# A new order of projection groups, and the even block's low-rank path and key inside the inverse's steps

## What was changed

The groups projected during odd blocks come in a new order, with one of the value tiles first. The load of a block's input is split into two halves with a semaphore each, and the wait for the later half stands where its rows are first used. The first fill before the inverse has seven slots, not six. In an odd block (next block even) the low-rank products run after the second inverse step, into banks 4 and 7, which the output projection uses after them; the key's norm runs before the state is first read. ScalarE's and VectorE's work for the next block is reordered to match. In even blocks that order stays.

```diff
-            GROUPS = ([(0, 2, 0), (2, 2, 1), (10, 1, 0), (11, 1, 1), (13, 4, 0)],
+            GROUPS = ([(10, 1, 0), (0, 2, 1), (2, 2, 0), (11, 1, 1), (13, 4, 0)],
                       [(12, 1, 0), (4, 2, 1), (6, 2, 0), (8, 2, 1), (13, 4, 0)])
...
-                    sp.dma_start(xT[:, :, par, :], rows_of(xt, n)).then_inc(xT_loaded[par], 16)
+                    for h in range(2):
+                        k = slice(h * KH, (h + 1) * KH)
+                        sp.dma_start(xT[:, k, par, :], rows_of(xt, n)[:, k]).then_inc(xT_loaded[par][h], 16)
...
                                 if seg is None:
-                                    pe.wait_ge(xT_loaded[1 - par], (n + 1 - (1 - par)) * 8 + 16)
+                                    pe.wait_ge(xT_loaded[1 - par][0], (n + par) * 8 + 16)
...
+                    if gr == 0 and q == 0 and k0 == KH and not prologue and seg is None:
+                        pe.wait_ge(xT_loaded[1 - par][1], (n + par) * 8 + 16)
...
-                def low_rank(pb):
+                def low_rank(pb, banks=(2, 3)):
...
-                def out_half(h):
+                def out_half(h, shared=False):
                     pv.wait(y2_ready, 1)
+                    if shared:
+                        nx.wait(e_ready, NP * (h + 1))
...
                     for i in range(STEPS - 1):
                         step(i)
                         fill(3 if i < LV else 2)
+                        if i == 1:
+                            early()
                         if i in (2, 3):
                             other(i - 2)
...
-                    fill(6)
+                    fill(7)
                     s.wait(bt_ready, 2)
-                    inverses(fill, (lambda h: None) if first else out_half, first)
+                    ahead_of = ahead and par == 1
+                    inverses(fill, (lambda: low_rank(0, (4, 7))) if ahead_of else (lambda: None),
+                             (lambda h: None) if first else (lambda h: out_half(h, ahead_of)), first)
+                    if ahead_of:
+                        key_norm()
                     from_state(0, first)
-                    if ahead:
-                        low_rank(1 - par)
+                    if ahead and not ahead_of:
+                        low_rank(1)
                     solve(0)
                     fill(2, halves=True)
                     state_and_output(0, first)
                     fill(2, halves=True)
-                    if ahead:
+                    if ahead and not ahead_of:
                         key_norm()
                     from_state(1)
...
# ScalarE, run: odd = ahead and par == 0 (next block odd), even = ahead and par == 1 (next block even)
+                    if even:
+                        exp_tanh(0)
                     if ahead:
                         take_group(n + 1, 1 - par, 0, seg)
                     take_step(0)
                     second_values(UV[1])
-                    if ahead:
-                        exp_tanh(1 - par)
+                    if odd:
+                        exp_tanh(1)
                     take_step(1)
...
+                    if even:
+                        exp_low_rank(0, (4, 7))
+                        key_square()
                     take_step(2)
+                    if even:
+                        exp_low_rank(1, (4, 7))
                     if ahead:
                         take_group(n + 1, 1 - par, 1, seg)
+                    if even:
+                        sigmoid(0)
                     take_step(3)
...
+                    if even:
+                        sigmoid(1)
                     take_step(4)
                     take_step(5)
...
-                    if ahead:
+                    if odd:
                         exp_low_rank(0)
                     take_u(0)
-                    if ahead:
+                    if odd:
                         exp_low_rank(1)
                         sigmoid(0)
                         key_square()
+                    if even:
+                        key_scale()
...
                     take_y(0)
-                    if ahead:
+                    if odd:
                         sigmoid(1)
                         key_scale()
+                    if even:
+                        decays()
                     take_u(1)
+                    if odd:
+                        decays()
# VectorE, run
                     first_factor()
-                    if not first:
+                    if even:
+                        tanh()
+                    elif not first:
                         group_scale(1 - par)
                     factor(0)
                     if not first:
+                        if even:
+                            group_scale(1 - par)
                         group_gate()
                     if ahead:
                         shift(n + 1, 1 - par, 0, seg)
                     factor(1)
-                    if ahead:
+                    if odd:
                         tanh()
+                    if even:
+                        key(0)
                     factor(2)
...
+                    if even:
+                        clamp(0)
+                        clamp(1)
                     factor(3)
...
                         shift(n + 1, 1 - par, 1, seg)
+                    if even:
+                        decay_sum()
                     last_factor()
...
                     if ahead:
                         shift(n + 1, 1 - par, 2, seg)
-                        key(1 - par)
+                    if odd:
+                        key(1)
                         clamp(0)
+                    if even:
+                        new_key(0)
                     state_sum(0)
-                    if ahead:
+                    if odd:
                         clamp(1)
                     s.wait(y_ps, 1)
                     new_state(0, s, s_ready)
-                    if ahead:
-                        decay_sum()
+                    if odd:
+                        decay_sum()
+                    if even:
+                        taken_key()
                     take_r(1)
-                    if ahead:
-                        new_key(1 - par)
-                    state_sum(1)
-                    if ahead:
-                        taken_key()
-                        shift(n + 1, 1 - par, 3, 1 if ahead == 1 else None)
-                        decayed_key()
+                    if odd:
+                        new_key(1)
+                    if even:
+                        decayed_key()
+                    state_sum(1)
+                    if odd:
+                        taken_key()
+                    if ahead:
+                        shift(n + 1, 1 - par, 3, seg)
+                    if odd:
+                        decayed_key()
```

More of the change, by code:

```diff
@@ L1012, in second_pass @@
             stmp = new("stmp", [P, NP, HD])
-            xT_loaded = [sem(f"xT_loaded{j}", st) for j in range(2)]
+            xT_loaded = [[sem(f"xT_loaded{j}{h}", st) for h in range(2)] for j in range(2)]
             h_loaded, stored = sem("h_loaded", st), sem("stored", st)
@@ L1181, in project @@
                                 for j in range(2 if seg is None else 1):
-                                    pe.wait_ge(xT_loaded[j], 16)
+                                    for h in range(2):
+                                        pe.wait_ge(xT_loaded[j][h], 16)
                                 if seg is None:
@@ L1185, in project @@
                             else:
-                                pe.wait_ge(xT_loaded[par], (n - par) * 8 + 16)
+                                for h in range(2):
+                                    pe.wait_ge(xT_loaded[par][h], (n - par) * 8 + 16)
                                 if seg is None:
-                                    pe.wait_ge(xT_loaded[1 - par], (n + 1 - (1 - par)) * 8 + 16)
+                                    pe.wait_ge(xT_loaded[1 - par][0], (n + par) * 8 + 16)
                                 s.wait(bt_ready, 2)
@@ L1222, in low_rank @@
                         for i, (part, rhs) in enumerate(((slice(0, LORA), th[0:LORA, :]), (slice(LORA, P), mix[LORA:P, 12, pb]))):
-                            last = nc.tensor.matmul(bank[2 + i][:, p * P:(p + 1) * P], up[part, p * P:(p + 1) * P], rhs,
+                            last = nc.tensor.matmul(bank[banks[i]][:, p * P:(p + 1) * P], up[part, p * P:(p + 1) * P], rhs,
                                                     start=True, stop=True)
@@ L1249, in out_half, with inverses @@
                     last.then_inc(out_ps.sem, 1)
-                def inverses(fill, other, first):
+                def inverses(fill, early, other, first):
                     def step(i):
@@ L1487, in exp_tanh, with exp_low_rank @@
                     hd(nc.scalar.activation(th[0:LORA, :], mix[0:LORA, 12, pb], ACT.Exp, scale=-2.0), eth_ready)
-                def exp_low_rank(i):
+                def exp_low_rank(i, banks=(2, 3)):
```

(54 more changed lines are left out.)

## The computation

```python
u = rms_norm(h, norm_gain) * (1 + scale) + shift
proj = u @ w_in
y_pool = multiscale_pool(proj[pool columns]) * silu(pool gate)      # first pass
p = proj[r|k|v|wd|ad];  p = p + (token_shift(p) - p) * mu           # second pass from here
w_log = -softplus(-(w0 + tanh(wd) @ w_lora_up)) - 0.5
decay = exp(-exp(w_log));  a = sigmoid(a0 + ad @ a_lora_up)
kk = k * k_k;  kk = kk * rsqrt(sum(kk * kk, per head) + 1e-12)
k = k * (1 + (a - 1) * k_a)
S_t = S_{t-1} diag(w_t) + (S_{t-1} a_t) b_t^T + v_t k_t^T;  y_t = S_t r_t    # a_t = -kk, b_t = kk * a
y = group_norm(y, per head) + sum(r * k * r_k) * v
h = h + gate * (concat(y_pool, y * silu(rg)) @ w_out)
out = rms_norm(h, final_gain)
```

## Baseline

| | |
|---|---|
| median of 3 runs | 2611.25 us (2610.56 to 2611.34) |
| the profiled execution's own time, its span | 2616.68 us, 2615.0 us |
| TensorE (PE) busy | 2479.5 us, 95% of the span |
| VectorE (DVE) busy | 1618.0 us, 62% |
| ScalarE (ACT) busy | 1150.6 us, 44% |
| TensorE's mean granted clock | 0.982 of full speed |
| chain that ended last | PE 81%, DVE 10%, ACT 5%, issue 3%, DMA 1% |

### One profiled run, no edit

The page is one execution under the profiler, slowest core; times in us unless marked ns, Lnnn a source line. Parts: engine busy times, 40 slices in busy tenths (PEclk is TensorE's granted clock), DMA queues, the critical chain, the costliest instruction groups (busy, mean ns, idle before and its releaser), DMA issues.

```text
span 2615.0 us, 65613 instructions
## 1 busy us (share of the span) xinstructions
PE 2479.5 (95%) x26533; PEld 1910.3 (73%) x26533; DVE 1618.0 (62%) x3226; ACT 1150.6 (44%) x2694; POOL 403.7 (15%) x534
## 2 busy tenths in 40 slices
PE   4999999999989999999999999999999999999985
PEld 4777777777657777777777777777777777777773
DVE  4563334333346667777666777776677777667774
ACT  4332222331114555545445555455455545445552
POOL 1410111110111111111111111121111111111110
PEclk7999999999989999999999999999999999999997
DMA  6613331235410001000000101000010000000100
GB/s 235 212 61 121 128 123 55 95 112 201 153 49 10 26 32 36 31 28 26 26 26 26 42 26 34 26 26 26 26 38 30 28 32 26 26 26 34 34 19 25
DMA packets 101259, 152.41 MB, mean 58 GB/s; under 512 B 3801, under 2 KB 70958, under 8 KB 100014
## 3 DMA queue, kind: packets, MB, share of 16 engines
q1 hardware_dynamic: 97550, 141.62, 15.8%
q10 hardware_dynamic: 3488, 7.34, 0.8%
HBM read 98.61 MB, written 50.33 MB: 57 GB/s over the span
## 4 chain that ended last, share of the span: by engine, by line
PE 81%; DVE 10%; ACT 5%; issue 3%; DMA 1%; SPq 0%; DVEq 0%; ACTq 0%; POOL 0%; POOLq 0%
PE banks L1207 19%; PE banks L383 14%; PE banks L1171 13%; PE banks L1247 9%; PE banks L459 8%; PE banks L1267 7%; DVE SM L1877 2%; PE banks L1323 1%; PE banks L1377 1%; PE banks L1310 1%; DMA gc<-in_w_ada 1%; DVE rn L1763 1%; PE banks L1331 1%; ACT prev L1475 1%; PE banks L1299 1%
## 5 line engine op out<-in xcount | busy, mean ns | idle before, releaser
L1207 PE MATMUL banks<-xT,wts 128*128 128x256 f32 (+1 forms) x2752 | 621.4, 378 | 8.6 <-issue 5.9
L1207 PEld LDWEIGHTS banks<-xT,wts 128*128 128x128 f32 x2752 | 491.6, 191 | 95.9 <-issue 34.4
L1171 PE MATMUL banks<-xT,wts 128*64 128x128 f32 (+1 forms) x5472 | 416.5, 302 | 0.0
L1541 ACT ACTIVATE LX<-banks 128x512 f32<-128x512 f32 (+1 forms) x384 | 184.7, 522 | 384.3 <-DVE WT L1822 214.7
L1171 PEld LDWEIGHTS banks<-xT,wts 128*64 128x64 f32 x5472 | 326.1, 137 | 34.4
L1660 POOL TENSOR_TENSOR BK<-k,egi 64x512 f32<-64x512 f32 x64 | 94.3, 1473 | 951.7 <-ACT egi L1512 897.4
L1247 PE MATMUL banks<-wo,Y 128*128 128x512 f32 x512 | 233.4, 599 | 4.7 <-DVE Y L1782 4.7
L383 PE MATMUL banks<-ts,wts 128*128 128x256 f32 x1024 | 233.1, 381 | 0.0
L459 PE MATMUL banks<-wo,yc 128*128 128x512 f32 x512 | 224.3, 597 | 0.0
L1822 DVE TENSOR_TENSOR WT<-banks,level_mask 128x256 f32<-128x256 f32 x256 | 102.8, 422 | 195.7 <-PE banks L1267 186.9
L383 PEld LDWEIGHTS banks<-ts,wts 128*128 128x128 f32 x1024 | 195.8, 191 | 27.4 <-DVE fgain L845 0.4
(11 more groups left out here) (194 smaller groups left out, 3742.1 us busy)
## 6 DMA issues: line engine op xcount, KB each, us to landing
wo<-in_x SPq DMA_DIRECT2D x8, 2048.0 KB, 9.3
xt_dram<-xT SPq DMA_DIRECT2D x32, 512.0 KB, 8.5
xr<-in_x SPq DMA_DIRECT2D x32, 512.0 KB, 6.1
h_dram<-xr SPq DMA_DIRECT2D x32, 512.0 KB, 2.7
xT<-xt_dram SPq DMA_DIRECT2D x32, 512.0 KB, 4.1
gate_row<-h_dram SPq DMA_DIRECT2D x32, 512.0 KB, 3.3
out<-gate_row SPq DMA_DIRECT2D x32, 512.0 KB, 2.6
wts<-in_w_in SPq DMA_DIRECT2D x4, 2048.0 KB, 8.1
```

The costliest lines, as they stand in the source:

```text
L1171: last = nc.tensor.matmul(o[half(c)], lhsT[:, half(c)], rhs, start=start, stop=stop)
L1207: last = one(to, w2_tile(k, t0 + q), x, start=(k == 0), stop=(k == KT - 1))
L1541: s(nc.scalar.activation(to, of, ACT.Copy), lx_ready, hold=False)
```

## Forecast, written ahead of the run

TensorE sets the second pass's time, VectorE the odd block's stretch between copies of R; 3.0 us of new waits against 2.4 us removed give 0.6 us more per pair, 9 us over 15 pairs: 2620 us, range 2602 to 2632 us.

## Measured

The kernel now needs 0.72% more time.

The changed kernel takes 2631.99 us (median of 5 runs, 2623.08 to 2636.40), against 2611.25 us before (5 runs, 2609.15 to 2612.09). The ratio is 1.0072, with a 95% interval of 1.0057 to 1.0087: 0.7% slower. The profiled execution took 2628.24 us, its span is 2626.5 us.

What follows compares the result with a forecast made beforehand.

Steps and rivals of the forecast that it cites:

- Three old waits: TensorE's waits at the odd block's second inverse step (1.1 us), even block's Gram products (0.67) and first inverse step (0.64) go.
- low-rank products as cover: Odd block, between reading the state and the solve: nothing covers VectorE's 0.42 us copy of R; 0.6 us of waiting.
- VectorE's stretch: Odd block, between the two copies of R: grows from 8.2 to 9.7 us, so TensorE waits about 2.4 us.
- The list of operations: Between the copies of R: 2.8 us of operations and about 1.0 us idle leave; 5.3 us of key and mixing work enter.
- The way to the other side: New key's products fall in VectorE's idle time: 1.3 us less per pair, 2592 us; faster by over 0.2% had chance 0.25.

## Review

### Why the prediction was right, and where its size was off

The main cause: in the odd block VectorE now forms the next block's key products between its two copies of R (the solve's input, which TensorE makes from the state), on the way from one chunk's state to the next, and two of its operations there meet GpSimd's product of the same key. The stretch from copy to copy grew from 8.22 to 10.57 us, and TensorE waits 1.94 us before it reads the state for the second chunk and 1.31 us before the second solve. With VectorE's order alone put back, which also makes GpSimd start later, both waits are gone and the kernel takes 2596.6 us instead of 2632.0 us (2612.5 us for the kernel before, run beside it). With VectorE's new order kept and only GpSimd held back, the two waits are 0.99 and 0.35 us and the kernel takes 2600.7 us. So 1.9 of the 3.25 us of waits come from the meetings, and they decide that the change is slower and not faster.

- **The forecast was slower, 2620 us in a range of 2602 to 2632 us; measured were 2632.0 us**, at the upper edge. TensorE does wait for VectorE in the stretch that the forecast named; that this outweighs the saving was in part luck, as the last but one point shows.
- **Three old waits would go, 2.4 us per pair.** Right. Neither the inverse's steps nor the Gram products wait in the changed kernel. With the group order, the fill and the split loads alone the inverse's waits are gone and the kernel takes 2604.5 us. The wait of the Gram products goes only with VectorE's products moved ahead: in that kernel, which leaves them late, it is 1.6 us.
- **Without the low-rank products as cover the first solve would wait 0.6 us for the copy of R.** Right: 0.69 us, and it stays, at 0.7 us, in the three further kernels that keep the low-rank products inside the inverse: with VectorE's order put back, with GpSimd held back, and with the new key's products moved into VectorE's idle time. As the whole cause it falls: it is 0.69 of 3.94 us of new waits.
- **VectorE's stretch would become 9.7 us and TensorE would wait 2.4 us in it.** The mechanism was right, and this term was mis-sized: 10.57 us, and 1.94 + 1.31 = 3.25 us. The list of operations was right; three durations were not. The new state, the normed key and its product with `a` were put at 0.87 + 0.69 + 1.65 = 3.21 us, from the kernel before. They took 1.83 + 1.65 + 0.69 = 4.17 us. The 1.65 us was no property of that product but a meeting with GpSimd, which in the kernel before lay off the way from state to state. GpSimd's line of the kernel before, to be set beside that product of VectorE, which began at 1566.78 us:

```profile
1564.84 3.04 POOL L1660 TENSOR_TENSOR BK<-k,egi 64x512 f32<-64x512 f32 x2 [29.89 <-ACT egi L1512]
```

In the changed kernel GpSimd's product meets the new state and the normed key, and each is 0.96 us longer. The sum held one such meeting and there are two: 0.96 us more per pair, 14 us over 15 pairs, which is more than the 12 us between forecast and measurement.
- **That the meeting is GpSimd's doing is shown**: with GpSimd held back until the second copy of R, and nothing else changed, the two operations take 0.87 and 0.69 us, the waits fall to 0.99 and 0.35 us, and the kernel takes 2600.7 us, 0.4% faster than before (0.9946 to 0.9974). So without these two meetings the change would have paid. The sum had counted one such meeting without knowing it; with 0.69 us for that product it would have put the new waits at 2.0 us (with GpSimd held back they measure 0.69 + 0.99 + 0.35 = 2.03 us) against 2.4 us removed, a gain of about 5 us. VectorE's added work, the mechanism that the forecast named, does not by itself make the change slower: the sign was right because a duration carried over from the kernel before held a cost of another origin.
- **The way to the other side, the new key's products in VectorE's idle time**, was priced at 2592 us. It was not what the change does, but with the key's scalings and product before the inverse's last factor the kernel takes 2578.5 us, 1.4% faster than before (0.9847 to 0.9879): no wait over 0.3 us is left but the 0.69 us, and GpSimd meets nothing that TensorE waits for.

What stays open is how much of the changed kernel's spread (2623 to 2636 us) comes from the granted clock, and from which stretch; only one of its runs has a trace.

### What to carry to other kernels

When work is moved to where the busiest engine waited, add up the helper engine's operations between the two results that the busiest engine waits for, not its share of busy time: VectorE was busy 63% of the span and still set the pace in one stretch of 10 us. A product that feeds only the next block belongs in the helper's idle time (here 2.9 us before the inverse's last factor), not between two links of the state's chain. An operation that takes longer in one place than others of its shape in the trace may have met something; look for what runs on the other engines then before its duration is carried into a new place, because the meeting may stay behind or find another victim.

### What the runs showed of the hardware

A VectorE operation on two tensors in SBUF can be delayed by a GpSimd product beside it. New state, two operations: 0.87 us alone, 1.83 us beside it; normed key 0.69 and 1.65 us (1.29 us with VectorE's order put back); decayed key, two operations, 1.40 us and 2.36 or 2.87 us. The Trainium skill says, in "SBUF — State Buffer", section "Who interferes with whom", that a VectorE instruction with two SBUF inputs contends with a GpSimd instruction that reads SBUF, and that the one that issues second is blocked. The trace agrees, in that the delay moved with the start of GpSimd's product and not with the operation, and in that a product which VectorE had begun 0.22 us before GpSimd's kept its 0.69 us (1545.66 and 1545.88 us, with the key in the idle time). Not every operation inside GpSimd's recorded span is delayed: in the kernel before, the normed key began at 1566.06 us, inside 1564.84 to 1567.88 us, and took 0.69 us. The recorded spans of GpSimd are too rough to tell when each delay ended.

TensorE's clock fell after short waits, within otherwise dense work. The changed kernel, stretches of 2 us around one pair (busy times of the engines, granted clock, DMA share, GB/s):

```profile
1442.00:1444.00 2.00, 1.81 (x35) 1.57 (x29) 1.87 (x5) 1.75 (x5) 0.00 (x0) 1.00 0.09 25
1444.00:1446.00 2.00, 0.24 (x8) 0.27 (x10) 1.93 (x3) 0.61 (x1) 1.90 (x2) 1.00 0.71 238
1446.00:1448.00 2.00, 1.83 (x32) 1.43 (x27) 1.97 (x2) 0.00 (x0) 0.74 (x1) 0.66 0.03 10
1448.00:1450.00 2.00, 1.37 (x20) 1.29 (x22) 1.82 (x4) 0.16 (x1) 0.00 (x0) 0.50 0.00 0
1450.00:1452.00 2.00, 2.00 (x22) 2.00 (x20) 0.00 (x0) 1.57 (x6) 0.00 (x0) 0.50 0.00 0
1452.00:1454.00 2.00, 2.00 (x38) 2.00 (x35) 0.02 (x1) 0.00 (x0) 0.00 (x0) 0.63 0.00 0
1454.00:1456.00 2.00, 2.00 (x55) 2.00 (x53) 1.31 (x3) 1.01 (x2) 0.00 (x0) 1.00 0.03 8
```

After the wait of 1.95 us the grant is 0.50, the level of 1.2 GHz, and back at 2.4 GHz by 1454 us. That pair took 118.81 us, 2.45 us more than its neighbours (116.36 us). With the group order, the fill and the split loads alone, where the only long wait is 1.6 us in each pair, the mean grant fell to about 0.7 over 4 us behind that wait in three pairs (61.4 us against 59.8 us for the block). The 10 runs of that kernel show mean grants from 0.977 to 0.985 and times from 2613.7 down to 2596.3 us; the 14 of the kernel before show 0.983 or 0.984, and with the key in the idle time, where no wait is above 0.7 us, 0.982 to 0.984. These mean grants hold more than such waits: each of the six traces also shows falls near 730 us, ahead of the blocks, and at the end of the run, and between 700 and 800 us they show from 0.93 to 0.98. What the traces themselves show is that a wait of 1.6 us can cost more than its own length, in some of its occurrences; why in these and not in others, no run here shows.
